# First transfers reordered, one table of constants, a list of weight blocks for the scratch, and sample rows first

## What was changed

The loads of `setup()` and of the first stage get other priorities, some of them a dependence on an earlier transfer (`.deps.add`), and the weights of stage A's first projection are loaded ahead of `l0` (`early`). Four small transfers and their tables become columns of `par`. The identity is built first and has a tile record of its own. Only the 63 blocks named in `KEEP` are written to the scratch; the other 36 are read as float32 by all four stages. In stage C the samples are the first block instead of the last. The x blocks of stage B wait for another operation of stage A (`mark[1]`).

```diff
...
     def __init__(self, name, aps, sems=None, fifo=False, psum=False, caps=None, margin=0.0):
         self.name, self.aps, self.sems, self.fifo, self.psum, self.caps, self.margin = name, aps, sems, fifo, psum, caps, margin
         self.bfs = [a.bitcast(BF16) for a in aps] if aps[0].dtype == F32 else aps
-        self.free = [(0.0, ())] * len(aps)
+        self.free = [(-1.0, ())] * len(aps)
         self.held, self.sems2 = {}, None
         self.order, self.nxt = {0: [], 1: [], 2: []}, {0: 0, 1: 0, 2: 0}
 
...
     return np.ascontiguousarray(np.stack(out)), index
 
 
-PC = dict(c0=0, c1=8, on=16, lng=17, hm=21, lnb=22, gn=26)
-NPAR = 58
+KEEP = (["o0%d%d" % (h, k) for h in range(2) for k in range(2)] + ["%s%d" % (x, p) for x in ("f", "qc", "vc", "gc") for p in range(2)] + ["gu0_%d" % j for j in range(0, 22, 2)]
+        + ["gu1_%d" % j for j in range(22)] + ["d%d_%d%d%d" % (l, kg, h, k) for l in range(2) for kg in range(3) for h in range(1 + l) for k in range(2)])
+
+
+PC = dict(c0=0, c1=8, on=16, lng=17, hm=21, lnb=22, gn=26, qn=58, kn=122, sk=186, tbs=194)
+NPAR = 202
 
 
 def build_program(NG, WIDX):
...
                 S.op("pool", lambda e: e.dma_start(out=b.ap[:, 0:cols], in_=wsc[g][:, 0:cols]), r=[kept[name]], w=[b], dma=b, nbytes=256 * cols, lead=lead)
                 return b
             S.op("pool", lambda e: e.dma_start(out=b.ap[:, 0:cols], in_=wall[g][:, 0:cols]), w=[b], dma=b, nbytes=512 * cols, lead=lead, prio=prio)
-            if seen[name] == 2:
+            if seen[name] == 2 and name in KEEP:
                 kept[name] = k = Buf("kept " + name)
                 S.op("sp", lambda e: e.dma_start(out=wsc[g][:, 0:cols], in_=b.ap[:, 0:cols]), r=[b], w=[k], dma=Second(b), nbytes=256 * cols, lead=lead - 0.1)
             return b
...
             S.op("pool", lambda e: e.tensor_tensor(out=st.ap[0:rw, o:o + n], in0=st.ap[0:rw, i:i + n], in1=mhalf[0:rw, 0:n], op=ALU.pow), r=[r_mh], w=[st])
 
 
-        r_id, r_par, r_c, r_ws, r_bs, r_tab, r_es, r_pp, r_bS, r_mh, r_v1, r_k0 = [Buf(n) for n in ("id", "par", "c", "ws", "bs", "tab", "es", "pp", "bS", "mh", "v1", "k0")]
+        r_idb, r_id, r_par, r_c, r_ws, r_bs, r_tab, r_es, r_pp, r_mh, r_v1, r_k0 = [Buf(n) for n in ("idb", "id", "par", "c", "ws", "bs", "tab", "es", "pp", "mh", "v1", "k0")]
         r_hS = [Buf("S%d" % h) for h in range(8)]
-        s_bs, s_bS, s_vr = [mksem() for _ in range(3)]
-        csrc = [(par[:], par_d),
-                (qkn[:, 0:2, :], bass.AP(qkn_d.tensor, 0, [[0, 128], [64, 2], [1, 64]])),
-                (esB[:], bass.AP(sink_d.tensor, 0, [[0, 128], [1, 8]]))]
-
+        s_bs, s_vr = [mksem() for _ in range(2)]
         def setup():
             S.op("pool", lambda e: e.memset(maskT[:], 1.0), w=[r_id])
             S.op("pool", lambda e: e.affine_select(out=maskT[:], in_=maskT[:], compare_op=ALU.is_ge, fill=0.0, base=0, pattern=[[1, 128]], channel_multiplier=-1), w=[r_id])
             xt = []
             for kb in (1, 0):
                 x = pX.get("tb%d" % kb)
-                S.op("sp", lambda e, x=x, kb=kb: e.dma_start(out=x.ap, in_=tb_d[kb]), w=[x], dma=x, nbytes=1 << 19, prio=-1.895)
+                S.op("sp", lambda e, x=x, kb=kb: e.dma_start(out=x.ap, in_=tb_d[kb]), w=[x], dma=x, nbytes=1 << 19, prio=-2.25).deps.add(early["g0"].writer)
                 S.op("act", lambda e, x=x, kb=kb: e.activation(out=Tb[kb][:].rearrange("p h q -> p (h q)"), in_=x.ap, func=AF.Exp), r=[x], w=[r_tab])
             x1 = pX.get("ws")
-            S.op("sp", lambda e: e.dma_start(out=x1.ap, in_=wsT_d.rearrange("p g t -> p (g t)")), w=[x1], dma=x1, nbytes=1 << 19, prio=-1.865)
+            S.op("sp", lambda e: e.dma_start(out=x1.ap, in_=wsT_d.rearrange("p g t -> p (g t)")), w=[x1], dma=x1, nbytes=1 << 19, prio=-2.3).deps.add(early["u1"].writer)
             S.op("pool", lambda e: e.affine_select(out=x1.ap.rearrange("p (g t) -> p g t", g=8), in_=x1.ap.rearrange("p (g t) -> p g t", g=8), compare_op=ALU.is_ge, fill=0.0, base=0,
                                                    pattern=[[0, 8], [1, 128]], channel_multiplier=-1), w=[x1])
             S.op("act", lambda e: e.copy(out=WsT[:].rearrange("p g t -> p (g t)"), in_=x1.ap), r=[x1], w=[r_ws])
-            S.op("sp", lambda e: e.dma_start(out=bsG[:], in_=bsr_d), w=[r_bs], dma=s_bs, nbytes=1 << 18, prio=-1.864)
-            S.op("sp", lambda e: e.dma_start(out=biasS[:], in_=tbs_d), w=[r_bS], dma=s_bS, nbytes=4096, prio=-1.85)
+            S.op("sp", lambda e: e.dma_start(out=bsG[:], in_=bsr_d), w=[r_bs], dma=s_bs, nbytes=1 << 18, prio=-2.29)
             S.op("dve", lambda e: e.memset(onesB[:], 1.0), w=[r_id])
             S.op("dve", lambda e: e.memset(rst[:], 1.0), w=[r_id])
             S.op("dve", lambda e: e.memset(rst[:].rearrange("p (b n) -> p b n", b=5)[:, :, 0:1], 0.0), w=[r_id])
...
                 return i
             S.op("dve", bsf, r=[b3, r_par], w=[r_bs])
 
-        S.op("pool", lambda e: e.memset(identB[:], 1.0), w=[r_id])
-        S.op("pool", lambda e: e.affine_select(out=identB[:], in_=identB[:], compare_op=ALU.is_ge, fill=0.0, base=0, pattern=[[-1, 128]], channel_multiplier=1), w=[r_id])
-        S.op("pool", lambda e: e.affine_select(out=identB[:], in_=identB[:], compare_op=ALU.is_ge, fill=0.0, base=0, pattern=[[1, 128]], channel_multiplier=-1), w=[r_id])
-        S.op("pool", lambda e: e.tensor_copy(out=identF[:], in_=identB[0:16, 0:16]), w=[r_id])
+        S.op("pool", lambda e: e.memset(identB[:], 1.0), w=[r_idb], prio=-3.0)
+        S.op("pool", lambda e: e.affine_select(out=identB[:], in_=identB[:], compare_op=ALU.is_ge, fill=0.0, base=0, pattern=[[-1, 128]], channel_multiplier=1), w=[r_idb], prio=-3.0)
+        S.op("pool", lambda e: e.affine_select(out=identB[:], in_=identB[:], compare_op=ALU.is_ge, fill=0.0, base=0, pattern=[[1, 128]], channel_multiplier=-1), w=[r_idb], prio=-3.0)
+        S.op("pool", lambda e: e.tensor_copy(out=identF[:], in_=identB[0:16, 0:16]), r=[r_idb], w=[r_id])
         S.op("dve", lambda e: e.memset(mhalf[:], -0.5), w=[r_mh])
         for i in range(6):
             S.op("dve", lambda e, i=i: e.memset(pV.aps[i], 1.0), w=[r_v1])
...
 
         def out_proj(st, name, bl):
             for half in range(2):
-                w = [load_w("%s%d%d" % (name, half, k), prio=0.02 * half + 0.01 * k - 1.83 if S.key[0] == 0 else None) for k in range(2)]
+                w = [load_w("%s%d%d" % (name, half, k), prio=0.06 * half + 0.03 * k + 0.15 if S.key[0] == 0 else None) for k in range(2)]
+                mark.extend(x.writer for x in w)
                 for blk in bl:
                     n = rows(blk)
                     b = bank()
...
         mark = []
 
         def l0(st):
-            first = st is stages[0]
-            pr = lambda v: v - 2.0 if first else None
-            w_kv = load_w("kv", prio=pr(0.02))
-            w_q = [load_w("q%d" % k, prio=pr(0.05 + 0.01 * k)) for k in range(2)]
-            w_u = [load_w("u%d" % c, prio=pr(0.09 + 0.01 * c)) for c in range(2)]
-            w_g = [load_w("g%d" % c, prio=pr(0.13 + 0.01 * c)) for c in range(2)]
+            names = ("kv", "q0", "q1", "u0", "u1", "g0", "g1")
+            w_kv, *w6 = [early[x] if st is stages[0] else load_w(x) for x in names]
+            w_q, w_u, w_g = w6[0:2], w6[2:4], w6[4:6]
             if st.samples:
                 kall, vall = [load_src(pW, x, src) for x, src in (("kall", ckt_d), ("vall", cvt_d))]
-            allb = st.kv + ([SB] if st.samples else [])
+            allb = ([SB] if st.samples else []) + st.kv
             norm(st, allb, 0)
             qT = {}
 
...
             for blk in allb:
                 qk(blk)
             gate_u()
-            mark.append(S.all[-2])
             for blk in st.body:
                 gate_v(blk)
                 if blk != SB:
...
             stream[0] = s
 
         at(0, 0)
-        for (dst, src), buf in zip(csrc, (r_par, r_c, r_es)):
-            S.op("sp", lambda e, dst=dst, src=src: e.dma_start(out=dst, in_=src), w=[buf], dma=mksem(), nbytes=16384, prio=-2.1)
-        for b, v in zip(stages[0].kv, (0.0, 0.03, 0.04, 0.07, 0.08)):
-            load_x(b, prio=v - 2.0)
+        early = {}
+
+        for i, b in enumerate(stages[0].kv):
+            load_x(b, prio=-2.5 + 0.02 * i)
+            if i == 0:
+                S.op("sp", lambda e: e.dma_start(out=par[:], in_=par_d), w=[r_par], dma=mksem(), nbytes=512 * NPAR, prio=-2.49)
+        for i, x in enumerate(("kv", "q0", "q1", "u0", "u1", "g0", "g1")):
+            early[x] = load_w(x, prio=-2.5 + 0.02 * i if i < 3 else -0.06 + 0.03 * i)
+        early["q0"].writer.deps.add(X[2].writer)
         at(0, 1)
         setup()
         at(0, 0)
...
         S.op("dve", lambda e: e.tensor_scalar(out=pp[:, 16:24], in0=pp[:, 0:8], scalar1=0.25, scalar2=-0.25, op0=ALU.mult, op1=ALU.add), w=[r_pp])
         S.op("dve", lambda e: e.tensor_scalar(out=pp[:, 0:8], in0=pp[:, 0:8], scalar1=0.25, scalar2=0.75, op0=ALU.mult, op1=ALU.add), w=[r_pp])
```

(39 more changed lines are left out.)

## The computation

```python
for l in range(DEPTH):                                  # DEPTH = 2
    hp, hs = _rms(xp, norm_mix[l]), _rms(xs, norm_mix[l])
    if l % 2 == 0:
        q, k, v, zu, zv = _ab_project(hp, w_in_ab[j], q_norm[j], k_norm[j])   # 1024 -> 1792 columns
        a = _swa_prompt(q, k, v, rel_bias, attn_sink[j])                      # window 128, bias table, sink
        b, gv = _chunk_gmlp(zu, zv, gmlp_ln_g[j], gmlp_ln_b[j], gmlp_w_s[j], gmlp_b_s[j])
        xp = xp + jnp.concatenate([a, b], axis=-1) @ w_out_ab[j]
        ...                                                                   # the same for xs, with the cache
    else:
        o, s = _hgrn_mixer(hp, w_in_c[j], lb[l], c_out_norm[j], w_out_c[j], s0)
        xp = xp + o
        ...
    xp = _ffn(xp, norm_ffn[l], w_gate[l], w_up[l], w_down[l])                 # D_FF = 2816
    xs = _ffn(xs, norm_ffn[l], w_gate[l], w_up[l], w_down[l])
```

## Baseline

| quantity | value |
|---|---|
| median time | 1789.07 us |
| profiled execution | 1793.04 us, span of its slowest core (3) 1791.7 us |
| spans of the 8 cores | 1771.2 to 1791.7 us |
| TensorE busy | 1653.0 us, 92% of the span |
| VectorE, ScalarE, GpSimd busy | 59%, 34%, 25% |
| queue of the weight loads (software_dynamic) | 204.50 MB, 55.5% of 16 DMA engines' span |
| queue of the other loads and of the scratch writes (q1) | 73.89 MB, 11.8% |
| chain of work that ended last | PE 79%, DMA 12%, with weights from `wall` 6% and `bsG` 2% |

### Its profile

One profiled execution on the slowest core, in us unless ns is written; L12 is line 12 of the kernel. 1 busy time (PEld: TensorE's weight loads), 2 busy tenths in 40 slices (PEclk: granted clock), 3 DMA queues, 4 the chain that ended last, 5 costly groups with the idle time before them and its releaser, 6 DMA issues.

```text
span 1791.7 us, 34214 instructions; the slowest of 8 cores (1771.2 to 1791.7 us)
## 1 busy us (share of the span) xinstructions
PE 1653.0 (92%) x11207; PEld 999.7 (56%) x11207; DVE 1063.4 (59%) x2191; ACT 608.6 (34%) x1157; POOL 442.2 (25%) x763
## 2 busy tenths in 40 slices
PE   2799999999978999889997999999999989989998
PEld 2355445766546774555654765655655457656443
DVE  3584745766447775636644575577776566655433
ACT  2553314543126552324213331334341254432110
POOL 2452222111122223311313321222232221112110
PEclk9899999999989999989998999999999989999999
DMA  9599889999999998898988443445455434432742
GB/s 180 131 186 173 157 132 165 198 194 208 215 201 193 191 182 179 191 193 178 218 202 233 154 127 107 141 153 168 150 176 178 154 120 133 133 109 83 238 152 82
DMA packets 84075, 298.38 MB, mean 167 GB/s; under 512 B 9904, under 2 KB 11344, under 8 KB 83872
## 3 DMA queue, kind: packets, MB, share of 16 engines
q0 software_dynamic: 56800, 204.50, 55.5%
q1 hardware_dynamic: 20784, 73.89, 11.8%
q10 hardware_dynamic: 6320, 17.81, 2.8%
HBM read 330.26 MB, written 70.75 MB: 224 GB/s over the span
## 4 chain that ended last, share of the span: by engine, by line
PE 79%; DMA 12%; DVE 3%; issue 3%; ACT 1%; POOL 1%; SPq 1%; ACTq 0%; DVEq 0%; POOLq 0%
PE bank L1014 31%; PE bank L1032 17%; PE bank L741 9%; PE bank L1067 6%; DMA wt<-wall 6%; PE bank L1098 4%; PE bank L1143 3%; DMA bsG<-bsr 2%; PE bank L1244 2%; PE bank L887 1%; DMA X<-xin 1%; DMA y<-X 1%; DMA X<-sin 1%; PE bank L732 1%; PE bank L952 1%
## 5 line engine op out<-in xcount | busy, mean ns | idle before, releaser
L1014 PE MATMUL bank<-hT,wt 128*128 128x264 bf16 (+3 forms) x4224 | 680.5, 316 | 8.5 <-DVE hT L735 3.6
L1014 PEld LDWEIGHTS bank<-hT,wt 128*128 128x128 bf16 x4224 | 409.0, 99 | 233.3 <-issue 20.6
L1032 PE MATMUL bank<-wt,af 128*128 128x512 bf16 (+1 forms) x1540 | 354.1, 384 | 23.6 <-DMA wt<-wall 20.5
L1018 ACT ACTIVATE ft<-bank 128x320 f32<-128x320 f32 (+3 forms) x264 | 122.2, 466 | 460.9 <-PE bank L1014 447.0
L1032 PEld LDWEIGHTS bank<-wt,af 128*128 128x128 bf16 (+1 forms) x1540 | 147.5, 98 | 204.0 <-issue 41.1
L1019 DVE SCALAR_TENSOR_TENSOR ft<-ft,bank 128x320 f32<-128x320 f32 (+3 forms) x264 | 136.7, 521 | 199.7 <-ACT ft L1018 198.6
L1037 DVE SCALAR_TENSOR_TENSOR X<-bank,X 128x512 f32<-128x512 f32 (+1 forms) x210 | 144.4, 688 | 144.8 <-PE bank L1032 144.4
L638 POOL DMA_DIRECT2D wt<-wsc x198 | 110.9, 561 | 478.5 <-PE bank L1014 155.2
L640 POOL DMA_DIRECT2D wt<-wall x198 | 110.8, 563 | 471.5 <-PE bank L1014 146.0
L1020 DVE TENSOR_TENSOR af<-ft,bank 128x320 bf16<-128x320 f32 (+3 forms) x264 | 137.0, 520 | 58.0 <-PE bank L1014 40.4
L726 ACT ACTIVATE hb<-X 128x1024 bf16<-128x1024 f32 (+1 forms) x72 | 75.8, 1053 | 200.4 <-DVE X L754 118.8
(11 more groups left out here) (187 smaller groups left out, 1670.6 us busy)
## 6 DMA issues: line engine op xcount, KB each, us to landing
wt<-wall POOLq DMA_DIRECT2D x190, 512.0 KB, 11.0
wt<-wsc POOLq DMA_DIRECT2D x190, 512.0 KB, 4.4
wsc<-wt SPq DMA_DIRECT2D x95, 512.0 KB, 9.9
X<-xin SPq DMA_DIRECT2D x18, 512.0 KB, 8.1
y<-X ACTq DMA_DIRECT2D x16, 512.0 KB, 10.3
X<-sin SPq DMA_DIRECT2D x16, 512.0 KB, 5.6
sts<-X ACTq DMA_DIRECT2D x16, 512.0 KB, 3.8
wt<-wall POOLq DMA_DIRECT2D x8, 256.0 KB, 11.6
```

Source lines behind the costliest of these rows:

```text
L1014: i = e.matmul(b.ap[:, 0:n], lhsT=w.ap[:, o + k * 128:o + k * 128 + 128], rhs=hT[st.par][:, k, lo:lo + n], start=(k == 0), stop=(k == 7))
L1018: S.op("act", lambda e, t=t, bg=bg, n=n: e.activation(out=t.ap[:, 0:n], in_=bg.ap[:, 0:n], func=AF.Tanh, scale=0.5), r=[bg], w=[t])
L1032: i = e.matmul(b.ap[0:n], lhsT=act[k].ap[:, st.sl(blk)], rhs=w[k // 4].ap[:, (k % 4) * 512:(k % 4) * 512 + 512], start=(k == 0), stop=(k = ...
```

## Measured

The kernel now needs 1.4% less time.

The changed kernel takes 1763.47 us, the median of 4 runs (1762.2 to 1770.06), against 1788.8 us of the kernel before on the same chip: a ratio of 0.9861, 95% interval 0.9833 to 0.989. That is 25.3 us less by the medians. The profiled execution took 1762.2 us; its slowest core is again core 3, with a span of 1760.6 us, 31.1 us less than before; the profiled execution of the kernel before (1793.04 us) was 4 us above its median, so the traces differ by more than the medians. Times and ratios are of executions in which neither die ran slower at a lower granted clock.

The account below looks back on a forecast made before the run. The prediction took TensorE to bound the kernel as a whole, but not where the change acts. Its terms, 14 + 7 + 4 = 25 us, taken from 1789 us gave 1764 us, with a range of 1749 to 1783 us.

Parts of the forecast that it names:

- The opening, 14 us: First 60 us: with the identity early, TensorE starts near 10 us instead of 24.17 us, a gain of 14 us.
- The table bsG as the gate of the opening: Opening: VectorE reaches table bsG only at 54.77 us; with about 3.5 MB less ahead, it should land near 35 us.
- Waits for weights, 7 us: Between 440 and 900 us: TensorE waits 14.0 us for weights, of which 7 us were counted back.
- The sample rows, 4 us: TensorE waits 4.1 us for the sample row written into the cached values; sample rows first should give 4 us back.
- The way to the other side: Opening's gain ends at the full DMA stretch, 72 float32 loads cost some 0.3 us each: 1800 us; chance of slower 0.05.

## Looking back

### Why the prediction was right

The main cause is two gains in two stretches in which the DMA engines were nearly full. At the start, what is needed first no longer shares them with ten weight blocks and the tables: the first block of x is there at 5.82 us instead of 16.60 us. In the first half, 36 weight blocks are no longer written as bfloat16 copies to the scratch: the weight load behind TensorE's longest wait lands after 15.6 to 18.6 us on the eight cores instead of 26.1 to 28.5 us. The opening's edits alone made the kernel 0.83% faster (0.9917, interval 0.9897 to 0.9937), the shorter list of written blocks alone 0.60% (0.994, 0.9922 to 0.9958), and together they measured 0.9861.

The predicted 1764 us came out as 1763.47 us. The sum was 14 us for the opening, 7 us for waits for weights and 4 us for the sample rows. Alone, the opening gave about 14.8 us, the shorter list 10.7 us, and the sample rows nothing. Two of the three terms held in kind, but the hit within 1 us is luck: 4 us counted for the samples met about 4 us counted too few elsewhere.

- **The opening, 14 us: right in size.** TensorE starts at 10.46 us instead of 24.17 us (near 10 us was forecast) and does 35.61 us of work in its first 60 us instead of 22.38 us, 13.2 us more; the difference is still there at 450 us. The forecast put the start down to the early identity. Most of it is the order of the transfers: of the 13.7 us, 10.8 us are the earlier first block of x, and 2.9 us the shorter way from this block to the first transpose (7.57 us before, 4.64 us after). The identity built early in the kernel before, without the new order of transfers, shortened that way to 4.77 us, moved the first transpose by 3.6 us and made the kernel slower (1.0031), as the order of work changed with it. The new order without the early identity wasn't run. The Trainium skill, "DMA: Bandwidth & Descriptors", section "Issuing engines are not separate DMA queues", says that transfers started by different engines run on the same 16 DMA engines and interleave. The trace agrees: the x blocks, issued by SyncE, took a median of 22.6 us to land beside the ten weight loads that GpSimd issued in the first 9 us; in the changed kernel, with one weight load issued in the first 5 us, they took 11.9 us.
- **The table bsG as the gate of the opening: wrong.** It was to land near 35 us; it was issued at 4.17 us and took 13.3 us. The tables that are waited for now are `WsT` and `Tb`, which the change holds back: VectorE's operations on `bsG`, which also need a product of `WsT`, ran at 47.99 us, and the last `Tb` was worked on at 52.79 us, with TensorE waiting 3.72 us for what follows. The first product of the gated unit came 20 us sooner, and 13.2 us of that were left at 60 us.
- **Waits for weights, 7 us: right in kind, too small.** The row that the forecast was read from fell from 14.0 to 7.0 us between 450 and 900 us on the slowest core; as a mean of the eight cores all waits for weights fell from 16.4 to 5.6 us, 10.8 us, and TensorE's work there rose by 13.4 us. With the shorter list alone that work is the same as with the whole change (428.9 us, a mean of the eight cores), and with the full list beside the changed opening it stays at 418.0 us (415.5 us before).
- **Why the writes cost time: the weight loads land later beside them.** TensorE's longest wait for weights, 11.8 to 14.0 us on the eight cores before, was for a load that was issued in time, 4.4 us behind the one ahead of it, but took 26.1 to 28.5 us to land. In every kernel that writes all blocks this load took 24.8 us or more, in every one with the short list and no added writes 18.6 us or less, whatever the opening and the order of work. So for this wait neither held buffers nor the order is the cause. With 36 writes from a constant table added to the changed kernel, in the same order of TensorE's work, the ratio went from 0.9861 to 0.9975 and the waits for weights to 13.7 us (a mean of the cores). In that run loads were also issued later, as GpSimd waited for the writes that remain (32.3 us instead of 7.5 us); so what held buffers cost elsewhere in the kernel before, where these waits were 15.8 us, stays open.
- **The sample rows, 4 us: wrong, they give nothing.** The 4.1 us was a wait of the slowest core; as a mean of the eight cores it was 1.3 us, and 1.5 us after. On that core one wait in the chain became shorter (4.1 to 1.8 us) and the next longer (3.8 to 4.7 us), and with the sample rows put last again the kernel measured 0.9844 (0.9823 to 0.9864), no slower than the whole change.
- **The way to the other side came only in a small part.** It had the opening's gain end at the full DMA stretch and TensorE wait some 0.3 us for each of the 72 float32 loads. With the opening alone, 0.83% stayed. After 900 us, while the DMA share rose from 0.49 to 0.60, TensorE's idle time rose from 46.8 to 50.0 us as a mean of the cores (to 49.1 us with the shorter list alone; with the changed opening and all blocks written it was 44.5 us). That is 2 to 6 us for all these loads, by the kernels that are compared, instead of 22 us. Some of them come sooner: of the bfloat16 loads that were issued before 900 us, 14 on the slowest core, 4 are left.

### What to carry to other kernels

Read the DMA share by stretch, not as one number for the span: here a copy that saves traffic later was a loss, because its write lay in a stretch in which the DMA engines are full (a share of 0.95 to 0.98) and most of its saving in one that has room (0.49). Less copying made the total traffic larger (419.6 MB instead of 401.0 MB, read and written) and the kernel faster. At the start of a kernel, hold back what isn't needed first, and look at what then comes last: here the wait moved to the tables that were put at the end. Before a wait of one core goes into a sum, look at the other cores: the 4.1 us of the slowest core were 1.3 us on average.

### What the runs showed of the hardware that was not expected

- The weight load behind TensorE's longest wait (256 KB at its destination, read as float32) took 26.1 to 28.5 us to land on the eight cores of the kernel before and 15.6 to 18.6 us with 36 scratch writes fewer, issued at the same distance behind the load ahead of it.
- The DMA time of the two kinds of transfer can be estimated from the queues' shares, if the other transfers take as long as before. The 36 writes less took q1 from 11.8% of 1791.7 us to 9.0% of 1760.6 us, 53 us of all 16 engines, or 1.5 us for a block of 512 KB. The 72 loads that became float32 took the other queue from 55.5% to 61.1%, 81 us more at the same 204.50 MB at the destination, or 1.1 us more for a block. With the shorter list alone the same sums give 46 and 84 us. So the change adds some 28 us of DMA time in all, and is faster.
- With the identity alone built first in the kernel before, one product that came to stand earlier in TensorE's queue held it 12.6 us, and the kernel was 0.31% slower.
